# HGRN heads: level products in 64-wide column tiles, and the diagonal as a rounded product summed with ones

### Which function is being tuned?

```python
qf = silu(q) * DK ** -0.5
logf = min(log_sigmoid(z) + log1p(lb * exp(-z)), 0)
kf = -expm1(logf)
# per chunk, with bcum = cumsum(logf):
o_inter = einsum("bhcd,bhde->bhce", qc * exp(bcum), state)
decay = where(causal, exp(bcum_i - bcum_j), 0)
attn = einsum("bhid,bhijd,bhjd->bhij", qc, decay, kc)
o = o_inter + einsum("bhij,bhje->bhie", attn, vc)
state = exp(b_last) * state + einsum("bhcd,bhce->bhde", kc * exp(b_last - bcum), vc)
```

### What was edited?

1. Each level's products are issued as column tiles: instead of one 128 x 128 float32 matmul for a chunk pair (4 a level), one for the left and one for the right 64 keys (8 a level), each with 64 stationary and 64 streamed columns, into the upper or the lower 64 partitions of xb. For levels 1 to 6 the streamed columns are two runs of 32.
2. The diagonal is no longer the diagonal of eight key x query matmuls. VectorE multiplies keys and queries element by element, ScalarE rounds the product (kq_hi), VectorE writes the rest (kq_lo), and TensorE sums over the channels with the all-ones matrix: four rounded matmuls 512 wide. The eviction into attn becomes two operations on 64 partitions each.
3. The order: in the later heads the diagonal comes after the second half of the value tile (before: between its halves), then a quarter tile, then level 1. Levels 1 and 2, 3 and 4, 5 and 6 each stand together, and 5 moves beside the next head's first tile; level 7 comes a quarter later, directly before keys_turn.

```diff
--- before.py
+++ after.py
@@ -230,6 +230,7 @@
         hg["oc"] = at("hg_oc", CONV + 2 * UB + ROW, [P, T])
         hg["rt"] = at("hg_rt", CONV + 2 * UB + 2 * ROW, [P, T])
 
+        kq_hi, kq_lo = (at(f"kq_{x}", ARENA + i * ROW, [P, T], F32R)[:] for x, i in (("hi", names.index("state")), ("lo", names.index("qpf"))))
         osq_hi, osq_lo = (at(f"osq_{x}", ARENA + i * ROW, [P, T], F32R)[:] for x, i in (("hi", names.index("krt")), ("lo", names.index("osq"))))
 
         yb_hi = [at(f"yb_hi{s}", ARENA + s * 8 * ROW, [P, KB, HALF], F32R) for s in range(2)]
@@ -354,6 +355,7 @@
             sem(s) for s in ("vtr_done", "vtok_done", "kr_ready", "ktr_done", "krt_done", "ds_done", "state_ready"))
         out_done, osq_done, osq_hi_done, osq_split, oc_done, hstat_done, hrt_done, hy_ready, hy_stored, hy_free = (
             sem(s) for s in ("out_done", "osq_done", "osq_hi_done", "osq_split", "oc_done", "hstat_done", "hrt_done", "hy_ready", "hy_stored", "hy_free"))
+        kq_ready, kq_hi_done, kq_split = (sem(s) for s in ("kq_ready", "kq_hi_done", "kq_split"))
         gate_stored = sems("gate_stored")
         csum_ready, cmean_mm, cdev_ready, cdev_sq, cvar_ready, cvar_mm, cstd_ready = (
             sem(s) for s in ("csum_ready", "cmean_mm", "cdev_ready", "cdev_sq",
@@ -529,12 +531,29 @@
 
                 pe.wait_ge(lv_ready, LEVELS * h + l)
                 pe.wait_ge(lv_free, (LEVELS + 1) * h + max(l - 1, 1))
+                w = CHUNK // 2
+                bank = xb[:, (l % 2) * HALF:(l % 2 + 1) * HALF]
                 for c in range(NCH // 2):
-                    w = CHUNK // 2
-                    mm = nc.tensor.matmul(pairs(xb, (l % 2) * HALF + c * w, HALF // 2, 1, w, w)[:, :, 0],
-                                          hkp[l % 3][:, c * CHUNK:(c + 1) * CHUNK],
-                                          pairs(hqp[l % 4], c * w, HALF // 2, 1, w, w)[:, :, 0], start=True, stop=True)
+                    for side in range(2):
+                        rows = slice(side * w, (side + 1) * w)
+                        keys = hkp[l % 3][:, c * CHUNK + side * w:c * CHUNK + (side + 1) * w]
+                        if l < LEVELS:
+                            cols = slice(c * w + side * w // 2, c * w + (side + 1) * w // 2)
+                            out_, queries = (x.rearrange("p (s n) -> p s n", s=2)[:, :, cols] for x in (bank[rows], hqp[l % 4][:]))
+                        else:
+                            cols = slice(side * HALF // 2 + c * w, side * HALF // 2 + (c + 1) * w)
+                            out_, queries = bank[rows, cols], hqp[l % 4][:, cols]
+                        mm = nc.tensor.matmul(out_, keys, queries, start=True, stop=True, tile_position=(0, side * w))
                 mm.then_inc(lv_done, 1)
+
+            def diagonal(h):
+
+                pe.wait_ge(kq_split, h)
+                for n in range(2):
+                    cols = slice(n * HALF, (n + 1) * HALF)
+                    nc.tensor.matmul(xb[:, cols], ones[:], kq_hi[:, cols], start=True, stop=False)
+                    mm = nc.tensor.matmul(xb[:, cols], ones[:], kq_lo[:, cols], start=False, stop=True)
+                mm.then_inc(diag_done, 1)
 
             def keys_turn(h):
 
@@ -575,10 +594,11 @@
 
                 take(m, 0)
                 quarter_of(0, 0, 0)
+                level(h - 1, LEVELS - 2)
                 level(h - 1, LEVELS - 1)
                 quarter_of(0, 0, 1)
+                quarter_of(0, 1, 0)
                 level(h - 1, LEVELS)
-                quarter_of(0, 1, 0)
                 keys_turn(h)
                 quarter_of(0, 1, 1).then_inc(mm_done, 1)
                 chunk_states(h)
@@ -597,29 +617,19 @@
                     tiles_beside_tail(m, h)
                 take(m + 1, 0)
                 half_of(0, 0)
-                if first(h):
-                    half_of(0, 1).then_inc(mm_done, 1)
-                pe.wait_ge(evac[1], m + 1)
+                half_of(0, 1).then_inc(mm_done, 1)
                 if not first(h):
                     pe.wait_ge(oc_done, h)
-                per_chunk(NCH, lambda c, ch: nc.tensor.matmul(
-                    xb[:, ch], hg["k"][:, ch], hg["q"][:, ch], start=True, stop=True)).then_inc(diag_done, 1)
-                if first(h):
-                    take(m + 1, 1)
-                    quarter_of(1, 0, 0)
-                    level(h, 1)
-                else:
-                    half_of(0, 1).then_inc(mm_done, 1)
-                    level(h, 1)
-                    take(m + 1, 1)
-                    quarter_of(1, 0, 0)
+                diagonal(h + 1)
+                take(m + 1, 1)
+                quarter_of(1, 0, 0)
+                level(h, 1)
                 level(h, 2)
                 quarter_of(1, 0, 1)
+                quarter_of(1, 1, 0)
                 level(h, 3)
-                quarter_of(1, 1, 0)
                 level(h, 4)
                 quarter_of(1, 1, 1).then_inc(mm_done, 1)
-                level(h, 5)
                 pe.wait_ge(evac[0], m + 2)
                 if not first(h):
                     pe.wait_ge(hy_ready, h)
@@ -1173,16 +1183,26 @@
                                                  ALU.mult, ALU.mult)
                 ins.then_inc(evac[1], 1)
                 dve.wait_ge(evac[1], m + 1)
+                dve.wait_ge(ylru_stored, 16 * KB // 2)
+                mul(hg["qpf"][:], k[:], q[:]).then_inc(kq_ready, 1)
                 queries(h, 1, last)
                 last = widen(h, 1)
-                dve.wait_ge(ylru_stored, 16 * KB // 2)
+                dve.wait_ge(kq_hi_done, h + 1)
+                low(kq_lo, hg["qpf"][:], kq_hi).then_inc(kq_split, 1)
                 queries(h, 2, last)
                 if not first(h):
                     normed_output(h, gated)
 
                 dve.wait_ge(diag_done, h + 1)
-                v.tensor_tensor(hg["attn"][:].rearrange("p (n c) -> p n c", c=CHUNK), xb[:].rearrange("p (n c) -> p n c", c=CHUNK),
-                                ident[:].rearrange("p (o c) -> p o c", o=1).to_broadcast([P, NCH, CHUNK]), ALU.mult).then_inc(lv_free, 1)
+                if first(h):
+                    s.wait(s.at(v.memset(hg["attn"][:], 0.0)))
+                w = CHUNK // 2
+                for side in range(2):
+                    part = slice(side * w, (side + 1) * w)
+                    out_, scores = (x[part, :].rearrange("p (n c) -> p n c", c=CHUNK)[:, :, part] for x in (hg["attn"], xb))
+                    ins = v.tensor_tensor(out_, scores, ident[part, part].rearrange("p (o c) -> p o c", o=1).to_broadcast([w, NCH, w]),
+                                          ALU.mult)
+                ins.then_inc(lv_free, 1)
                 dve.wait_ge(lv_free, (LEVELS + 1) * h + 1)
                 if first(h):
                     dve.wait_ge(mask_in, 16)
@@ -1763,6 +1783,9 @@
                 a.activation(hg["qs"][:], ps[1][:], ACT.Sigmoid).then_inc(hsigq, 1)
                 if not first(h):
                     output_norm(h)
+                act.wait_ge(ylru_stored, 16 * KB // 2)
+                act.wait_ge(kq_ready, h + 1)
+                copy(kq_hi, hg["qpf"][:]).then_inc(kq_hi_done, 1)
                 act.wait_ge(mm_done, 2 * m + 3)
                 for n in range(2):
                     ins = copy(hg["vt"][:, n * HALF:(n + 1) * HALF], turned(ps[0], n))
```

### What does the profiler show before the change?

The page is one execution under the profiler, slowest core; times in us unless marked ns, Lnnn a source line. Parts: engine busy times, 40 slices in busy tenths (PEclk is TensorE's granted clock), DMA queues, the critical chain, the costliest instruction groups (busy, mean ns, idle before and its releaser), DMA issues.

```text
span 2504.5 us, 31325 instructions
## 1 busy us (share of the span) xinstructions
PE 2478.6 (99%) x11554; PEld 2057.9 (82%) x11554; DVE 1489.8 (59%) x1647; ACT 584.6 (23%) x790; POOL 1225.7 (49%) x953
## 2 busy tenths in 40 slices
PE   8999999999999999999999999999999999999998
PEld 5788888888888888888888887788778888888887
DVE  6896577688888887699554637652871231622223
ACT  4100444422222222111122214252331110211011
POOL 0433333322232222333567767745776666766664
PEclk9999999999999999999999999999999999999999
DMA  7222122211111112333664445422532233423233
GB/s 273 93 76 81 62 74 68 75 34 50 42 42 47 45 50 101 117 143 109 244 219 150 143 143 160 175 87 78 166 118 93 97 96 98 163 92 101 93 100 118
DMA packets 85973, 270.14 MB, mean 108 GB/s; under 512 B 7952, under 2 KB 11280, under 8 KB 84880
## 3 DMA queue, kind: packets, MB, share of 16 engines
q1 hardware_dynamic: 73936, 246.13, 29.1%
q10 hardware_dynamic: 11968, 23.07, 2.6%
HBM read 224.60 MB, written 44.56 MB: 107 GB/s over the span
## 4 chain that ended last, share of the span: by engine, by line
PE 92%; DVE 2%; POOL 2%; issue 1%; DMA 1%; ACT 1%; SPq 0%; ACTq 0%; POOLq 0%; DVEq 0%
PE ps L393 27%; PE ps L395 27%; PE ps L394 27%; PE xb L534 2%; PE ps L457 1%; POOL w_lo L2052 1%; PE ps L447 1%; DMA w_raw<-wall 1%; POOL w_hi L2050 1%; PE xb L605 1%; PE xb L557 1%; PE xb L560 0%; PE xa L548 0%; PE xb L393 0%; PE xb L395 0%
## 5 line engine op out<-in xcount | busy, mean ns | idle before, releaser
L2052 POOL TENSOR_TENSOR w_lo<-w_raw,w_hi 128x1024 fp32r<-128x1024 f32 x308 | 779.3, 2530 | 25.7
L2049 POOL TENSOR_TENSOR small<-small 128x1 f32<-128x1 f32 x308 | 84.6, 275 | 1190.7 <-PE ps L395 1004.5
L393 PE MATMUL ps<-h_hi,w_hi 128*128 128x512 f32 x1408 | 557.1, 396 | 0.2 <-DVE hg_zc L1152 0.2
L395 PE MATMUL ps<-h_hi,w_lo 128*128 128x512 f32 x1408 | 549.2, 390 | 0.0
L394 PE MATMUL ps<-h_lo,w_hi 128*128 128x512 f32 x1408 | 548.9, 390 | 0.0
L393 PE MATMUL ps<-yb_hi,w_hi 128*128 128x512 f32 x1024 | 402.2, 393 | 2.5 <-POOL w_lo L2052 1.9
L394 PE MATMUL ps<-yb_lo,w_hi 128*128 128x512 f32 x1024 | 398.9, 390 | 0.0
L395 PE MATMUL ps<-yb_hi,w_lo 128*128 128x512 f32 x1024 | 398.9, 390 | 0.0
L2050 POOL TENSOR_SCALAR w_hi<-w_raw 128x1024 fp32r<-128x1024 f32 x308 | 343.7, 1116 | 0.0
L395 PEld LDWEIGHTS ps<-h_hi,w_lo 128*128 128x128 f32 x1408 | 264.3, 188 | 55.4
L393 PEld LDWEIGHTS ps<-h_hi,w_hi 128*128 128x128 f32 x1408 | 264.8, 188 | 53.7 <-issue 1.2
(11 more groups left out here) (287 smaller groups left out, 2938.9 us busy)
## 6 DMA issues: line engine op xcount, KB each, us to landing
w_raw<-wall SPq DMA_DIRECT2D x312, 512.0 KB, 3.5
gst<-gate_d SPq DMA_DIRECT2D x24, 512.0 KB, 4.5
w_kv<-wall SPq DMA_DIRECT2D x16, 512.0 KB, 4.8
x_d<-xx ACTq DMA_DIRECT2D x16, 512.0 KB, 3.1
gate_d<-sigb SPq DMA_DIRECT2D x12, 512.0 KB, 2.6
gate_d<-gbuf SPq DMA_DIRECT2D x12, 512.0 KB, 2.8
xs_xa<-x_d ACTq DMA_DIRECT2D x12, 512.0 KB, 5.2
x_sb<-xT SPq DMA_DIRECT2D x2, 2048.0 KB, 15.6
```

Of the source, the lines that this page charges most:

```text
L393: nc.tensor.matmul(out, wh, xh, start=start, stop=False)
L395: return nc.tensor.matmul(out, wl, xh, start=False, stop=stop)
L2049: nc.gpsimd.tensor_tensor(small[:, 13:14], small[:, 12:13], small[:, 12:13], ALU.add)
L2052: nc.gpsimd.tensor_tensor(w_lo[:, u], w_raw[:, u], w_hi[:, u].bitcast(F32), ALU.subtract).then_inc(w_split, 1)
```

### How fast was the old version?

| | |
|---|---|
| median of 3 runs | 2506.85 us (2506.58 to 2506.98) |
| the profiled execution, time | 2506.27 us |
| its span | 2504.5 us |
| TensorE (PE) busy | 2478.6 us, 99% |
| VectorE (DVE) busy | 1489.8 us, 59% |
| ScalarE (ACT) busy | 584.6 us, 23% |
| GpSimd (POOL) busy | 1225.7 us, 49% |
| granted TensorE clock | 0.998 of full speed |
| chain that ended last | PE 92%, DVE 2%, POOL 2% |
| one HGRN head, 844.5 to 903.9 us: busy | PE 59.40, DVE 48.21, ACT 14.97, POOL 16.11 us of 59.40 |

### What did the forecast say?

TensorE bounded the old kernel; VectorE's 59.2 us loop up to the turned keys would set the new pace. 7 x 0.2 = 1.4 us plus up to 1.6 in the first head: 3 us, 2503.5 us, 8 in 10 between 2493 and 2512.

### Faster or slower?

The edit cost 0.78% of the run time.

| | before | after |
|---|---|---|
| median of the runs | 2506.72 us (2506.01 to 2506.98) | 2525.76 us (2523.16 to 2529.26) |
| ratio, 95% interval | | 1.0078 (1.0066 to 1.0091) |
| span of the profiled execution | 2504.5 us | 2524.9 us |
| PE / DVE / ACT / POOL busy | 2478.6 / 1489.8 / 584.6 / 1225.7 us | 2473.8 / 1510.3 / 592.3 / 1226.9 us |
| granted TensorE clock, whole span | 0.998 | 0.993 |

The kernel got 19 us slower, although TensorE is busy 5 us less. The chain that ended last (start us, us, engine, tile, line) shows a head of the new kernel, as the earlier trace rows does for the old one: 891.05 - 829.67 = 61.38 us.

What follows compares the result with a forecast made beforehand.

Steps and rivals of the forecast that it cites:

- The step that failed: VectorE followed from a head's query to the turned keys: keys ready 39.7 us after the query's tile, loop 59.2 us.
- the turned keys: Where TensorE takes the keys, 2.7 us after VectorE turned them; forecast to wait some 2 us there in each head.
- Added work on VectorE: Between query and turned keys: product and low part, 1.22 us each, plus 0.1 us for splitting the diagonal's eviction.
- The saving on TensorE: TensorE's work of a head falls by 3 to 4 us, but this was not expected to show in the time.
- The diagonal: On TensorE in a head: four 512-wide rounded products, about 0.9 us instead of 1.78, 0.9 less.
- A level: On TensorE: falls from 0.89 to perhaps 0.5 us if the two column tiles run side by side.
- The first head: No earlier head's output to norm, so VectorE's added operations fit into a pause; gains up to 1.6 us.
- The way to the other side: Column tiles don't overlap and drain the array, or VectorE meets GpSimd's splitting longer: head +0.7 us, 2512 us; slower 0.21.

### Why was the prediction wrong?

**What was forecast.** 2503.5 us, 3 us faster, with VectorE and not TensorE setting the pace of a head. Measured: 2525.76 us, 19 us slower.

**The main cause is the new order of TensorE's work.** The order alone, with the old 128-wide levels and the old diagonal, takes the kernel from 2506.0 to 2521.3 us; the column tiles alone make it 2503.45 us; and moving one quarter tile from behind levels 5 and 6 to ahead of them, and nothing else, brings the changed kernel back to 2507.15 us. Level 6 may not start before VectorE has copied the scores of level 4. In the kernel before, five quarter tiles (2.7 us each) stood between level 1 and level 6, in the new order four, since one went ahead of level 1. TensorE's work in between falls from 19.0 to 16.8 us, and with the column tiles to 15.1 us. VectorE's work on levels 2 to 5 there does not shrink. It grows, from 13.7 to 16 or 17 us: the output gate's tile ends 11.0 us after level 1 began instead of 14.8, that frees a weight buffer, and GpSimd splits the next weights while VectorE still works on level 5. In the changed kernel one more widening takes 2.75 us instead of 0.69; with the order alone level 5's keys and queries take 1.57 and 2.87 us instead of 0.69 each. In the kernel before, this delay fell behind the copy that level 6 waits for (GpSimd's splitting began at 927.46, the copy ended at 925.72). The Trainium skill, SBUF — State Buffer, section "SBUF: two separate sides", describes the port pair that VectorE and GpSimd share as a lock held for a whole instruction; the trace agrees, the widening that began at 877.78 ended at 880.53, 0.55 us after GpSimd's operation did (877.28 + 2.70).

**The step that failed.** The prediction followed VectorE to one place only, the turned keys, because that was the one place it took for the tight one (2.7 us of slack in the kernel before). There the account was good: with the quarter moved, a head takes 58.9 us (forecast 59.2) and TensorE waits 1.6 us at the turned keys (forecast 2). That the last turned keys start 2.7 us earlier there (forecast 3) is in part luck: the first head turns its keys 0.7 us later instead of up to 1.6 earlier, and the seven others gain 0.5 us each instead of 0.2. But level 6 stands 8.5 us ahead of the turned keys in the changed kernel and waits for an earlier product of the same VectorE chain. It had 4.3 us of slack before and 2.7 us of wait after, 7.0 us in all: 3.9 us went from TensorE's side (19.0 to 15.1), 2.5 us came on VectorE's (13.65 to 16.11), and VectorE begins the stretch 0.6 us later behind level 1.

**Added work on VectorE.** The two operations of the new diagonal (1.2 us each) were counted as the cost. In the later heads the product takes 2.5 us, beside GpSimd's splitting, but the queries' product behind it, which met the splitting before, now takes 0.68 instead of 1.87 us, so the sum of 2.5 us was about right. Taking the two out gives only 2520.2 us, and putting the diagonal back to its old place as well 2521.7 us: VectorE then waits 2.4 us for level 1, which the order holds back. In the new order the new diagonal costs the difference, 4 to 6 us, with its saving on TensorE already set against it.

**The saving on TensorE** was forecast at 3 to 4 us a head; it is 2.1 us in the changed kernel with 2.7 us of products that nobody needs put into the wait before level 6: a head takes 60.0 us there, 2.7 of them filling, against 59.4 before. Where levels 5 and 6 are not parted by the filling it would be some 0.3 us more, an estimate from the cost of a pair below. The diagonal did what was counted (0.9 for 1.8 us). A level was mis-sized, at perhaps 0.5 us: a lone one delays the products around it by 0.82 us (the product after the next starts at 861.10, 1.27 us after the last at 859.83; two products take 0.45) against 0.89 for a wide one, a pair takes 1.29 instead of 1.78. So the second level of a pair adds 0.46 us and the way into column tiles and back some 0.35 us. The Trainium skill, TensorEngine Tiling (Array Packing), section "Tiling Modes", says that different tiles execute in parallel and that a change of mode drains the engine. The trace agrees: half the time for the same streamed columns, and a cost of 0.35 us that a pair pays only once, as a lone level does.

**The clock was not in the forecast.** After the 2.73 us of idling the granted clock is 0.50 (1.2 GHz) where it had been 1.00, and seven products pass at half speed. With the idling filled with 2.7 us of products that nobody needs, the clock stayed at 1.00 through the heads and the kernel took 2514.6 us, 11 us less than the changed one (7.2 us of it up to the last turned keys, the rest because a wait behind the heads did not occur either). In the profile of the changed kernel the clock accounts for 6 x 1.4 = 8.4 us in the heads (61.4 against the 60.0 of the filled kernel, and against 59.9 in the one head whose clock did not fall) and for at least 13 products, 0.2 us longer each, 2.6 us in all, behind one wait at the start of the branch products: more than half of the 20.4 us of its span. It follows from the wait and is not needed for a loss: with the new order alone the clock did not fall, and the kernel still lost 15 us. The Trainium skill, TensorE: Matmul & The Clock Gate, Part 1, has an idle engine fall to the lower of two clocks; the trace agrees, with 0.50 behind the wait in six of the seven heads.

**The first head** was forecast to gain 1.6 us and lost 2.4: TensorE waits there for the low part of the product (1.3 us), for the diagonal's eviction (0.7 us) and for the scores before two levels (2.1 us).

**The way to the other side** was named as the column tiles draining the array, or longer meetings with GpSimd. The change into column tiles and back does cost some 0.35 us a time, but as a loss this way is refuted by the tiles alone (2503.45 us). The second happens, through the order, and costs more than the 0.7 us a head that was named.

**Open:** why the wait at the start of the branch products grows from 0.5 to 2.6 us in the changed kernel. It is 2.4 us with the quarter moved and 2.0 us with the new diagonal at the old place, and does not grow in any kernel with the old diagonal, nor with the wait filled or the 128-wide levels back. The chain leads there over a store of the gates, a load of the HGRN output and VectorE's part of its splitting (3.44 us; 1.88 before); nothing was tried on it.

### What carries over to other kernels?

When the order of a busy engine changes, check every semaphore between it and its partner again, not only the one that is tightest now: write down, for each wait, what the engine still has to do up to it and what the partner has to do up to the release, both in the new order. Work put ahead of the first link of a chain is taken from between the links; a saving there only becomes a wait, and when the clock falls after it a wait costs more than its length (here 1.4 us on top of 2.7). A fixed delay by a third engine (here the weight splitting, triggered by the end of a tile) moves with the order too, so durations taken from the old place are not those of the new one.

### What did the runs show that was not expected?

- The length of a wait does not settle by itself whether TensorE's clock falls. Waits of 2.7 to 2.8 us before level 6 lowered it in six of the seven heads that had them, waits of 1.9 us in every other head, waits of 1.5 to 1.6 us at the turned keys in none. With the old diagonal back at its old place waits of 1.1 to 1.4 us and 1.65 us, 9.5 us apart, lowered it in three of seven heads; with it at the new place nearly the same waits lowered it in none.
- 2.7 us of useless products in a wait of each head made the changed kernel 11 us faster, still 8 us slower than the kernel before.
- Column tiles in full-precision float32 are worth little one level at a time (0.82 against 0.89 us) and more in pairs (1.29 against 1.78 us).
